# Regrouping small scheduled pieces between the weight blocks of a two-block transformer kernel

**Trace summary.** One profiled execution on the slowest core, in us unless ns is written; L12 is line 12 of the kernel. 1 busy time (PEld: TensorE's weight loads), 2 busy tenths in 40 slices (PEclk: granted clock), 3 DMA queues, 4 the chain that ended last, 5 costly groups with the idle time before them and its releaser, 6 DMA issues.

```text
span 3300.9 us, 39862 instructions
## 1 busy us (share of the span) xinstructions
PE 3288.0 (100%) x15436; PEld 2740.2 (83%) x15436; DVE 2084.4 (63%) x2843; ACT 1672.3 (51%) x2273; POOL 172.4 (5%) x241
## 2 busy tenths in 40 slices
PE   9999999999999999999999999999999999999999
PEld 7888888888888888888888888888888888888887
DVE  6557655756757755657667665665565667757664
ACT  5544444546654444546655454454444545555443
POOL 2000000000000000000000000000000321200000
PEclk9999999999999999999999999999999999999999
DMA  8665665565555565565556555555556555565555
GB/s 272 211 199 174 197 181 182 188 194 174 183 182 179 190 185 180 185 200 174 184 197 224 176 192 181 170 168 181 185 179 191 167 175 177 186 211 185 169 183 172
DMA packets 314620, 617.34 MB, mean 187 GB/s; under 512 B 20988, under 2 KB 23364, under 8 KB 314048
## 3 DMA queue, kind: packets, MB, share of 16 engines
q1 hardware_dynamic: 301808, 581.05, 55.3%
q0 software_dynamic: 10336, 27.45, 2.7%
q10 hardware_dynamic: 2288, 6.30, 0.5%
HBM read 608.10 MB, written 6.62 MB: 186 GB/s over the span
## 4 chain that ended last, share of the span: by engine, by line
PE 99%; DVE 0%; ACT 0%; issue 0%; DMA 0%; SPq 0%; ACTq 0%; DVEq 0%
PE acc L1597 30%; PE acc L1599 30%; PE acc L1598 30%; PE tr L1677 2%; PE nm L1778 1%; PE tr L1660 1%; PE tr L1597 0%; PE tr L1599 0%; PE tr L1598 0%; PE tr L1766 0%; PE sc L1752 0%; PE sc L1743 0%; PE tr L1778 0%; PE sc L1757 0%; PE nm L1720 0%; PE sc L1715 0%
## 5 line engine op out<-in xcount | busy, mean ns | idle before, releaser
L1166 DVE TENSOR_TENSOR weights_lo<-weights_raw,weights_hi 128x1024 fp32r<-128x1024 f32 x1103 | 1343.7, 1228 | 958.4 <-ACT weights_hi L888 954.2
L888 ACT ACTIVATE weights_hi<-weights_raw 128x1024 fp32r<-128x1024 f32 x1103 | 1163.8, 1059 | 1144.4 <-PE acc L1599 1105.0
L1597 PE MATMUL acc<-weights_hi,u_hi 128*128 128x512 f32 x3136 | 1239.4, 395 | 0.0
L1599 PE MATMUL acc<-weights_hi,u_lo 128*128 128x512 f32 x3136 | 1223.0, 390 | 0.0
L1598 PE MATMUL acc<-weights_lo,u_hi 128*128 128x512 f32 x3136 | 1221.5, 390 | 0.0
L1599 PEld LDWEIGHTS acc<-weights_hi,u_lo 128*128 128x128 f32 x3136 | 588.6, 188 | 123.7
L1597 PEld LDWEIGHTS acc<-weights_hi,u_hi 128*128 128x128 f32 x3136 | 589.0, 188 | 122.8 <-issue 4.0
L1598 PEld LDWEIGHTS acc<-weights_lo,u_hi 128*128 128x128 f32 x3136 | 589.3, 188 | 118.6
L1597 PE MATMUL acc<-weights_hi,y_hi 128*128 128x512 f32 x1280 | 502.9, 393 | 1.0 <-DVE y_lo L1170 1.0
L1599 PE MATMUL acc<-weights_hi,y_lo 128*128 128x512 f32 x1280 | 499.2, 390 | 0.0
L1598 PE MATMUL acc<-weights_lo,y_hi 128*128 128x512 f32 x1280 | 498.7, 390 | 0.0
(11 more groups left out here) (264 smaller groups left out, 1873.8 us busy)
## 6 DMA issues: line engine op xcount, KB each, us to landing
weights_raw<-in_w_in_dram SPq DMA_DIRECT2D x384, 512.0 KB, 3.6
weights_raw<-in_w_out_dram SPq DMA_DIRECT2D x256, 512.0 KB, 4.3
weights_raw<-in_a_w_in_dram SPq DMA_DIRECT2D x176, 512.0 KB, 4.2
weights_raw<-in_b_w_in_dram SPq DMA_DIRECT2D x112, 512.0 KB, 3.6
weights_raw<-in_c_w_in_dram SPq DMA_DIRECT2D x112, 512.0 KB, 4.3
weights_raw<-in_w_mem_kv_dram SPq DMA_DIRECT2D x63, 512.0 KB, 4.8
kv_scratch<-work ACTq DMA_DIRECT2D x8, 512.0 KB, 5.6
qk_tiles<-in_w_a_dram POOLq DMA_DIRECT2D x8, 512.0 KB, 4.4
```

What stands on the lines that cost most here:

```text
L888: SC_E.activation(WH[:, b % RING], RAW[:, b % RING], ACT.Copy).then_inc(sem("hi_done"), 1)
L1166: V.tensor_tensor(WL[:, b % RING], RAW[:, b % RING], WH[:, b % RING].bitcast(F32), ALU.subtract).then_inc(sem("lo_done"), 1)
L1597: T.matmul(dst, hi_l, hi_r, start=start, stop=False, **kw)
L1599: return T.matmul(dst, lo_l, hi_r, start=False, stop=stop, **kw)
```

**Timings so far.**

- time, median of 3 runs: 3305.05 us (3302.69 to 3305.9)
- profiled execution, its own time: 3302.69 us
- its span: 3300.9 us, 39862 instructions
- TensorE matmul (PE) busy: 3288.0 us, 100%
- VectorE (DVE) busy: 2084.4 us, 63%
- ScalarE (ACT) busy: 1672.3 us, 51%
- GpSimd (POOL) busy: 172.4 us, 5%
- mean granted TensorE clock: 1.000
- chain that ended last: PE 99%

**Computes.**

```python
def rg_lru(x, w_a, b_a, w_x, b_x, lam):
    ...
    r = jax.nn.sigmoid(jnp.einsum("bshi,hij->bshj", xh, w_a.astype(jnp.float32)).reshape(b_, s_, MIX_B)
                       + b_a.astype(jnp.float32))
    i = jax.nn.sigmoid(jnp.einsum("bshi,hij->bshj", xh, w_x.astype(jnp.float32)).reshape(b_, s_, MIX_B)
                       + b_x.astype(jnp.float32))
    log_a = -LRU_C * r * jax.nn.softplus(-lam.astype(jnp.float32))
    a = jnp.exp(log_a)
    u = x * i * jnp.sqrt(-jnp.expm1(2.0 * log_a))
    ...
    _, h = lax.associative_scan(combine, (a, u), axis=1)
    return h

def hybrid_layer(x, norm_g, w_in, ...):
    u = rms_norm(x, norm_g)
    p = u @ w_in
    qk, v, o, z_a, ig, fg, xb, z_b = jnp.split(p, SPLIT_AT, axis=-1)
    ...
    log_f = jax.nn.log_sigmoid(fg.astype(f32) + f_bias.astype(f32))
    h = mlstm_chunkwise(q, k, v, i_pre, log_f)
    ...
    y_b = rg_lru(xc.astype(f32), w_a, b_a, w_x, b_x, lam).astype(x.dtype) * jax.nn.silu(z_b)
    return x + jnp.concatenate([y_a, y_b], axis=-1) @ w_out

def gmlp_spatial_gating(z, ln_g, ln_b, w_s, b_s):
    u, v = jnp.split(z, 2, axis=-1)
    v = layer_norm(v, ln_g, ln_b)
    ...
```

**Patch.** Pieces move to other slots, mostly earlier and closer together. The five steps of the gate rows stand in slots 0, 1, 2, 3, 4 of their group instead of 0, 2, 4, 6, 8. The row copy of the norm factors (rx) moves two slots earlier, the spread of the gate rows and the copy of their columns 1 to 3 slots earlier. The second split of the recurrence's gate weights (wax) moves one slot later for groups 1 to 3. The layer norm of the spatial gating (ln) stands in three consecutive slots instead of every second one. The square root of the recurrence (lrq), a ScalarE piece of the slot after lru, becomes the last part of lru itself, in front of the next split; it does so in all four groups of both layers.

```diff
     def gate_rows(slot, two):
         pl.piece(slot, "gates_row", two=two)
         for r in range(2):
-            pl.piece(slot + 2 + 2 * r, "gates_ser", two=two, r=r)
-        pl.piece(slot + 6, "gates_sum", two=two)
+            pl.piece(slot + 1 + r, "gates_ser", two=two, r=r)
+        pl.piece(slot + 3, "gates_sum", two=two)
         if two:
-            pl.piece(slot + 8, "gates_exp")
+            pl.piece(slot + 4, "gates_exp")
...
-        pl.piece(base + 6, "rx")
+        pl.piece(base + 4, "rx")
...
-        pl.piece(base + 47, "spread", l=l)
-        pl.piece(base + 51, "gates_col", g=g, two=True)
+        pl.piece(base + 45, "spread", l=l)
+        pl.piece(base + 50, "gates_col", g=g, two=True)
...
-                pl.piece(pl.here() + 4 + w if p == 0 else pl.here() - 2 + 2 * w, "wax", w=w)
+                pl.piece(pl.here() + 4 + w if p == 0 else pl.here() - 2 + 3 * w, "wax", w=w)
             pl.piece(c + 1, "cvs")
             for w in range(2):
                 pl.piece(c + 3 + w, "lgate", l=l, p=p, w=w)
             pl.piece(c + 5, "lru", l=l, p=p)
-            pl.piece(c + 6, "lrq", l=l, p=p)
             pl.piece(c + 6, "lri", l=l, p=p)
...
-                pl.piece(pl.here() + 2 + 2 * j, "ln", a=i // 3, j=j)
+                pl.piece(pl.here() + 2 + j, "ln", a=i // 3, j=j)
...
-                pl.piece(base + 7, "rx")
+                pl.piece(base + 5, "rx")
...
-                pl.piece(base + 21, "gates_col", g=g, two=False)
-                pl.piece(base + 21, "spread", l=2)
+                pl.piece(base + 18, "gates_col", g=g, two=False)
+                pl.piece(base + 18, "spread", l=2)
...
                         i.then_inc(sem("lr_a"), 1)
-                    elif k == "lrq":
                         wait(act, "lr_th", p)
                         SC_E.activation(SQB, SQB, ACT.Sqrt).then_inc(sem("lr_sq"), 1)
```

**Effect.** The edit cost 0.52% of the run time.

The kernel after takes 3321.78 us (median of 5 runs, 3321.57 to 3322.41) against 3305.05 us before (median of 5 runs, 3302.69 to 3305.9): ratio 1.0052, 95% interval 1.0041 to 1.0063. It is slower by about 17 us. The profiled execution of after took 3322.01 us with a span of 3319.9 us; the one of before is the fastest of its runs, so the two traces differ by 19.0 us where the medians differ by 16.7.

What follows compares the result with a forecast made beforehand. The prediction took TensorE to bound the kernel everywhere, 3288.0 us busy of 3300.9. It summed 3305.05 + 6 (square root) - 1 (freed waits) to about 3310 us, range 3303 to 3316.

Steps and rivals of the forecast that it cites:

- within 0.2%: Whole kernel: time after the change within 0.2% of the time before; chance 0.64.
- its first mechanism: Slot after lru: split starts 2.26 us later behind table load and root, low part ends about 1639.0, TensorE stands 0.55 us.
- Root, term: Groups 1 to 3 of both layers: 0.55 us at the block plus 0.5 us later, 1.1 us a group, 6 us.
- almost nothing in group 0: Square root in group 0: almost no loss, as ScalarE has no extra eviction there.
- Layer norm, term: Closer layer norm: a low part comes about 3 us later and just meets its block, costing 0 to 0.5 us.
- Gate rows and rx have slack: Moved gate rows and norm-factor row copy: they have slack; the sum holds no cost for them.
- Freed waits: TensorE's waits: shorter chains can give back at most 7 us, perhaps 1 us.
- The way to 3300 us: Strongest other side: the ring absorbs the delayed splits, all short TensorE waits behind the start disappear, 3300 us, still within 0.2%.
- slower by over 0.2%: Whole kernel: time after the change more than 0.2% above the time before; chance 0.32.
- my sum of 5 us net: Whole kernel: 6 us lost at the root less 1 us from freed waits, added to 3305.05 us.

**Why the prediction missed.**

The change makes the kernel 17 us slower (3321.78 against 3305.05 us). The prediction was 3310 us, 3303 to 3316, and called "within 0.2%" the likeliest. The direction of its sum and its first mechanism, a split that comes too late behind the square root, were right; three of its terms were too small, and one place was left out. Below, a loss "by the matmul starts" is the growth of the distance between the same matmul in the traces before and after, paired by order, and "older delay" is what had been lost earlier in the trace.

**The main cause is the square root in front of the next weight split.** Moved alone in the kernel before, it took 3313.69 us against 3304.55: 9.1 us, over half of the loss. Put back alone in the kernel after, it gave 8.9 us back (3312.85 us). ScalarE now loads a table (1.28 us) and takes the root (1.06 us) before it rounds the next weight block; VectorE's low part, which ended 1.7 us before TensorE needed it, ends 0.7 us after the moment at which TensorE could take it. With the root left out and a copy of the same size in its place, which takes both table loads around it away, the low part ended 0.76 us ahead of its matmul and the kernel took 3313.03 us, as with the root put back.

The Trainium skill, page "ScalarE: Activation LUTs", section "Table sets: the hidden batching unit", puts exp and tanh in one set and sqrt in another. The trace agrees: no load stands between tanh and exp, one stands before each of the eight roots and one before the next tanh. The section "What ACT_TABLE_LOAD costs" there gives about 1283 ns for the load and about 1380 ns for a drain. The load is 1.28 us in this trace; no drain shows beside it, since the exp piece ends at 1649.61, the load starts at 1649.63 and the root at 1650.92; where page and trace differ, the trace decides here.

**Root, term mis-sized.** The prediction put it at 6 us: 0.55 us at the weight block just behind the root, 0.5 us later in the same group, six groups, and almost nothing in group 0. Its own 1.1 us in six groups are 6.6 us; the sum has 6. Measured by the matmul starts: 0.74 to 0.83 us, then 0.56 to 0.66, and 0.5 us in each group 0, together 9.4 us. Two small things were missing each time. The split came 2.4 us later, not 2.26, because the table load began only when the exponential had ended, where the split had overlapped its last 0.12 us. So the low part came 0.69 us late, where I had 0.55: its end in the trace after, 1654.19, less the 15.09 us of older delay is 1639.10, against a matmul at 1638.41. And a matmul does not start at the end of its operand but 0.15 us after it here (1654.19 to 1654.34), 0.05 us in group 0. Where matmuls had run without a gap, the first ones behind the wait also start 0.35 and 0.24 us apart (1668.49, 1668.84, 1669.08) instead of 0.227. In group 0, which the prediction set at almost nothing, 2.05 us had been to spare, again less than 2.4: the low part ends at 643.10 where the matmul was due at 642.78; it starts at 643.15, and the slower starts behind it bring 0.37 us to 0.51. The steps that failed are the margin of group 0, which was taken to hold, and the pricing of a late operand as its lateness alone.

**Late second wax split, left out.** The prediction had no term for the second split of the gate weights (wax), which moved one slot later. With it alone put back, the kernel after took 3317.79 us, 4.0 us less; with the root already put back, it gave 4.6 us (3312.85 to 3308.26). VectorE did this 1.22 us subtraction ahead of a pause; one slot later the operation it needs from ScalarE comes only after TensorE's transposes, so VectorE stood through the pause (3.28 us) and did the work afterwards, in front of the convolution. There the chain had no slack: before, the last low part of the convolution ended at 753.7 us and the gate matmuls began at 753.97. In the groups 2 and 3 the new place opens a pause of some 0.4 us where VectorE had none, and costs about 0.5 us. A piece that moves later has to be costed as closely as one that moves earlier; the prediction did not look at it.

**Layer norm, term mis-sized by its deadline.** I allowed 0 to 0.5 us for both places; each cost 1.25 us by the matmul starts, and with the layer norm put back beside root and wax the kernel took 3306.03 instead of 3308.26 us. The shift of the low part was estimated well, about 3 us: before, it ended at 1805.5 us; after, at 1824.8, which without the 16.5 us of older delay is 1808.3. The moment at which TensorE takes the block was not: the prediction had the low part just meet its block, and the matmul's row before says 1807.27, 1.0 us earlier.

**Gate rows, slack that was not there.** "Gate rows and rx have slack" holds for rx, whose matmuls cost 0.97 us where they now stand and give 0.97 us back where they stood. The gate rows lose 0.85 us in each of the first block's two layers by the matmul starts: their dense slots hold a reciprocal of 1.74 us and chains of small steps, and VectorE ends a weight low part 0.64 us too late behind them (334.30, where the matmul at 332.36 before, with 1.30 us of older delay, was due at 333.66). In time, with root, wax and layer norm as before, this was 3306.03 against 3304.55 us, inside the interval of the measurement.

**Freed waits.** The 1 us that earlier pieces were to give back did not come: of the short waits of TensorE in the trace before, only that for the first rows of the input is shorter after (2.3 us, was 2.6), and that for the low part of an activation in the first 50 us is longer (2.0 us, was 1.0). The way to 3300 us, on which all short waits disappear, had nothing behind it.

The four parts sum to 9.1 + 4.0 + 2.2 + 1.5 = 16.8 us, against 16.7 measured. That they meet so closely is luck: the 95% interval of each ratio is 3 to 4 us wide to either side, and against the kernel before that was timed beside them the root and wax put back alone gave 8.2 and 3.3 us. The parts of 1.5 and 2.2 us rest on the matmul starts, which give 9.4, 4.2, 2.5 and 1.7 us for root, wax, layer norm and gate rows, the same within 0.1 us at a place whenever that piece stands where it does in the kernel after. The share for "slower by over 0.2%", 0.32, was too low, since my sum of 5 us net held only stalls that I had looked for and none of those that I had not.

**What to carry to other kernels.**

In a kernel where TensorE never stands, the free quantity is the margin between the end of an operand's preparation and the start of the matmul that takes it; read it for every piece that moves, earlier or later, from the matmul's own row and not from a count of slots, and add some 0.2 us for the restart (0.14 to 0.27 us at the four places read here). Work on an engine that is idle half the time is free only up to that margin: here a split 0.95 us later cost nothing, and one 2.4 us later cost 1.4 us each time in the groups 1 to 3. So in such a kernel an operation that needs another table of ScalarE belongs behind the split that feeds TensorE, and a subtraction that now fills a pause of VectorE should not be moved behind the pause.

**What the runs showed of the hardware beyond expectation.**

The idle time in TensorE's rows understates what a wait costs. From before to after the idle time (span less busy) grew from 12.9 to 25.5 us, by 12.6, while the span grew by 19.0. At the first layer norm the row says 0.99 us idle, and the matmul starts 1.38 us after the one before it (1823.57 to 1824.95) where 0.227 is usual: 1.15 us lost. The cause lies in the rows themselves: each matmul record lasts 0.39 us while the starts are 0.227 us apart, so the last record before a wait covers the first 0.16 us of it; the slower starts behind the wait bring the loss to 1.27 us. The Trainium skill, page "Perfetto Trace Analysis", section "Summary: the profiler window per engine type", says that the end shown for TensorE is an estimate; the records here overlap, which fits it but does not show it. Start-to-start distances, matched between two traces by order, gave the same loss for the same place within 0.13 us in every trace, and 17.7 us for the moved pieces in all, beside 16.7 us by the medians.

The first 50 us of the kernel, with its first loads, take 0.4 to 1.7 us longer than in the trace before, in seven traces of kernels whose moved pieces all stand later. Differences below 2 us between two single traces mean something only by their place.
